# Rounds 2 and 3 of the spread of an expert's outputs in the second block's gate product

## The edit

In the matmul program rounds 0 and 1 stay after the gate product of block 0. Rounds 2 and 3 go from after the up product of block 0 to after the gate product of block 1. On VectorE their additions go from steps 8 and 9 (block 1, q 0 and 1) to steps 12 and 13 (block 1, q 4 and 5). The first and the last expert have the same code.

```diff
@@ VectorE, expert() @@
                     if j == 0 and q in (4, 5):
                         spread_add(NE * rnd, q - 4, e)
-                    if j == 1 and q in (0, 1):
-                        spread_add(NE * rnd, q + 2, e)
+                    if j == 1 and q in (4, 5):
+                        spread_add(NE * rnd, q - 2, e)
@@ TensorE, expert(), after the product b of block j @@
-                        if j == 0:
-                            if b == 0:
+                        if j < 2 and b == 0:
+                            if j == 0:
                                 pe.wait_ge(ye_lo_s, at(2 * NE * rnd + 1, e, 2))
                                 pe.wait_ge(pickT_read, at(NE * rnd + 1, e, 1))
-                            spread_round(NE * rnd, 2 * b, e)
-                            spread_round(NE * rnd, 2 * b + 1, e)
+                            spread_round(NE * rnd, 2 * j, e)
+                            spread_round(NE * rnd, 2 * j + 1, e)
                     if j == 1:
                         pe.wait_ge(spread_read, at(4 * NE * rnd + 4, e, 4))
```

## The program it belongs to

```python
def swiglu(x, wg, wu, wd):
    return (jax.nn.silu(x @ wg) * (x @ wu)) @ wd

def moe_swiglu(x, router, wg, wu, wd):
    b, s, d = x.shape
    t = x.reshape(b * s, d)                     # 256 x 1024
    logits = jnp.dot(t, router)
    top_v, top_i = lax.top_k(logits, TOP_K)     # 2 of 8
    top_w = jax.nn.softmax(top_v, axis=-1)
    combine = jnp.sum(jax.nn.one_hot(top_i, N_EXPERTS) * top_w[..., None], axis=1)
    out = jnp.zeros_like(t)
    for e in range(N_EXPERTS):                  # wg, wu: 1024 x 3584, wd: 3584 x 1024
        out = out + combine[:, e:e + 1] * swiglu(t, wg[e], wu[e], wd[e])
    return out.reshape(b, s, d)

h = h + moe_swiglu(rms_norm(h, ffn_norm_g[layer]), ...)
out = rms_norm(h, final_norm_g)
```

## Where the time went without the edit

| what | value |
|---|---|
| time, median of 3 runs | 1759.52 us |
| span of the profiled execution | 1757.3 us |
| TensorE matmul busy | 1676.2 us, 95% |
| VectorE busy | 1425.0 us, 81% |
| ScalarE busy | 1176.0 us, 67% |
| splits on VectorE (`wlo`, L638) | 882 x 1234 ns |
| additions to h in the loop (L956) | 32 x 745 ns |
| matmuls of the spread rounds (L1352) | 72 x 391 ns |
| share of TensorE in the chain that ended last | 80% |

### Profiler output for the unedited kernel

How to read it: one execution, slowest core, us unless ns; L and a number is a source line. 1 busy time by engine, 2 the same in 40 slices (tenths; PEclk the granted TensorE clock), 3 DMA queues, 4 the chain that set the end, 5 groups by cost and what they waited for, 6 DMA issues and landing times.

```text
span 1757.3 us, 28567 instructions
## 1 busy us (share of the span) xinstructions
PE 1676.2 (95%) x9458; PEld 1454.5 (83%) x9458; DVE 1425.0 (81%) x1706; ACT 1176.0 (67%) x1481; POOL 134.8 (8%) x107
## 2 busy tenths in 40 slices
PE   2899999999999999999999999999999999999997
PEld 2888998999898999788788788788788788788785
DVE  2699766555589976799899899898997997998996
ACT  2567654444466754578788787786886887887785
POOL 1144300000024420000000000000000000000001
PEclk7899999999999999999999999999999999999998
DMA  9954665666565456399899999999998998998992
GB/s 159 322 158 145 176 189 163 187 184 187 160 180 156 133 166 208 131 361 375 304 367 339 333 373 337 334 378 333 331 378 322 350 372 310 361 375 309 372 374 107
DMA packets 317163, 474.42 MB, mean 270 GB/s; under 512 B 14464, under 2 KB 161936, under 8 KB 317056
## 3 DMA queue, kind: packets, MB, share of 16 engines
q1 hardware_dynamic: 314752, 464.58, 76.3%
q0 software_dynamic: 2304, 8.61, 2.7%
HBM read 468.94 MB, written 4.19 MB: 269 GB/s over the span
## 4 chain that ended last, share of the span: by engine, by line
PE 80%; DVE 7%; ACT 5%; issue 4%; DMA 2%; SPq 0%; ACTq 0%; DVEq 0%
PE bank L1115 25%; PE bank L1117 25%; PE bank L1116 25%; ACT whi L377 4%; DVE wlo L638 2%; DMA raw<-in_w_in_dram 2%; PE bank L1367 1%; DVE cacc L747 1%; PE bank L1341 1%; PE bank L1224 1%; PE bank L1244 0%; SPq L262 0%; DVE h L956 0%; DVE root L669 0%; PE bank L1212 0%
## 5 line engine op out<-in xcount | busy, mean ns | idle before, releaser
L638 DVE TENSOR_TENSOR wlo<-raw,whi 128x1024 fp32r<-128x1024 f32 x882 | 1069.8, 1234 | 215.1 <-ACT whi L377 195.8
L377 ACT ACTIVATE whi<-raw 128x1024 fp32r<-128x1024 f32 x882 | 917.4, 1058 | 315.4 <-PE bank L1117 273.1
L1115 PE MATMUL bank<-whi,br_ab 128*128 128x512 f32 x968 | 381.5, 394 | 0.0
L1117 PE MATMUL bank<-whi,br_ab 128*128 128x512 f32 x968 | 377.2, 390 | 0.0
L1116 PE MATMUL bank<-wlo,br_ab 128*128 128x512 f32 x968 | 376.6, 389 | 0.0
L1115 PE MATMUL bank<-x_hi,whi 128*128 128x256 f32 x1056 | 303.2, 287 | 35.6 <-ACT stat L425 32.2
L1116 PE MATMUL bank<-x_lo,whi 128*128 128x256 f32 x1056 | 299.9, 284 | 0.0
L1117 PE MATMUL bank<-x_hi,wlo 128*128 128x256 f32 x1056 | 299.7, 284 | 0.0
L1115 PEld LDWEIGHTS bank<-x_hi,whi 128*128 128x128 f32 x1056 | 203.7, 193 | 39.3 <-DVE wlo L638 33.4
L1117 PEld LDWEIGHTS bank<-whi,br_ab 128*128 128x128 f32 x968 | 181.7, 188 | 38.5
L1115 PE MATMUL bank<-whi,br_c 128*128 128x512 f32 x528 | 208.4, 395 | 4.0 <-DVE wlo L638 3.9
(11 more groups left out here) (211 smaller groups left out, 1435.2 us busy)
## 6 DMA issues: line engine op xcount, KB each, us to landing
raw<-in_moe_w_gate_dram SPq DMA_DIRECT2D x224, 512.0 KB, 5.4
raw<-in_moe_w_up_dram SPq DMA_DIRECT2D x224, 512.0 KB, 5.7
raw<-in_moe_w_down_dram SPq DMA_DIRECT2D x224, 512.0 KB, 5.1
raw<-in_w_in_dram SPq DMA_DIRECT2D x104, 512.0 KB, 3.9
raw<-in_ffn_w_gate_dram SPq DMA_DIRECT2D x22, 512.0 KB, 3.8
raw<-in_ffn_w_up_dram SPq DMA_DIRECT2D x22, 512.0 KB, 3.8
raw<-in_ffn_w_down_dram SPq DMA_DIRECT2D x22, 512.0 KB, 3.5
raw<-in_w_out_dram SPq DMA_DIRECT2D x16, 512.0 KB, 3.9
```

What stands on the lines that cost most here:

```text
L377: act.activation(whi[:, u % SPLIT, :], raw[:, u % RAW, :], ACT.Copy).then_inc(hi_made, 1)
L638: dve.tensor_tensor(wlo[:, u % SPLIT, :], raw[:, u % RAW, :], whi[:, u % SPLIT, :], ALU.subtract).then_inc(lo_made, 1)
L1115: pe.matmul(out_ap, a[0], b[0], start=first, stop=False)
L1117: return pe.matmul(out_ap, a[1], b[0], start=False, stop=last)
```

## Expected

The prediction took TensorE to set the end of the experts' stage, waiting for VectorE at each expert's start. Two rounds laid bare, 8 x 0.91 = 7.3 us, on 1759.5 gave 1766.8 us, range 1763 to 1771 us.

## Measured

The edit cost 0.86% of the run time.

The kernel with rounds 2 and 3 in the second block's gate product took 1774.17 us (median of 5 runs, 1773.90 to 1775.79), against 1759.52 us before (5 runs, 1757.81 to 1761.04). The ratio is 1.0086, with a 95% interval from 1.0074 to 1.0098. The change costs 14.7 us by the medians.

A forecast was written before the change was run, and what follows sets the result against it.

The forecast's parts named there:

- The waits for the additions do not go away; they join the wait for the product.: Start of each expert: TensorE's two short waits (1.23 us) are added to its wait for VectorE's product of gate and up.
- It grows from 0.76 to about 2.9 us.: TensorE's wait for the gate and up product, before turning the first block's hidden values, grows from 0.76 to about 2.9 us.
- What was hidden beneath VectorE now runs where TensorE sets the pace, 8 x 0.91 = 7.3 us.: Four matmuls of rounds 2 and 3 now run after the turn, costing 0.91 us in each of 8 experts.
- The moved additions find room on VectorE in the second block.: Second block: the moved additions fit on VectorE, as its hidden values are turned only after four down product units.
- The sum is 7.3 us.: Whole change: 8 experts x 0.91 = 7.3 us added to 1759.5, giving 1766.8 us.
- The strongest way to the other side: the waits vanish, 1749.7 us.: Expert starts: VectorE's product comes early enough, waits of 0.17 and 1.06 us vanish, 9.8 us less; faster by over 0.2%: 0.05.

## Looking back

### Why the prediction missed

The prediction said 1766.8 us, in a range from 1763 to 1771; 1774.2 us was measured. The direction was right, the size was half of what came.

**Main cause.** The change does two things at the start of the experts. In each of the 8 it lays bare the four matmuls of the two moved rounds, which had run beneath VectorE's work (0.91 us per expert, 7.3 us in all). And it joins TensorE's short waits, and the time of the two rounds between them, into one wait for VectorE's product of gate and up, ahead of the four transposes that turn the hidden values ("the turn"): 3.47 us in six experts, 1.87 us in the first and 2.62 us in the last. Behind the wait of 3.47 us TensorE's granted clock fell in 5 of these six experts of the profiled run, from 1.00 to between 0.53 and 0.60 over the 3.6 us after (a mix of the full level of 2.4 GHz and the lower one of 1.2), which cost 1.6 us each time, 8.0 us in all. 7.3 + 8.0 = 15.3 us; the whole expert stage grew by 15.27 us. With the wait filled by 12 spare matmuls the clock stayed at 1.00 in all 8 experts and the kernel took 1764.9 us.

**"The waits for the additions do not go away; they join the wait for the product."** Right. The turn of the hidden values came 11.34 us behind the first spread round before and after. The product stands on VectorE behind the first two additions and the splits around them, and none of that moved. With the first two additions put behind the product as well, the wait fell from 3.47 to 2.16 us, and the kernel took 1757.5 us.

**"It grows from 0.76 to about 2.9 us."** The mechanism was right, the length was not: 3.47 us. The sum took the rounds at the distance of their starts (0.91 us for four). The idle times in the rows run from the end of a matmul, and the two pairs of matmuls, each alone between two waits, were busy for 0.73 and 0.74 us. 0.17 + 0.73 + 1.06 + 0.74 + 0.76 = 3.46 us. The prediction's own figure for how much earlier the unit in front comes, 2.7 us, gives the same: 0.76 + 2.7.

**"What was hidden beneath VectorE now runs where TensorE sets the pace, 8 x 0.91 = 7.3 us."** Right. With the two rounds made twice at the old place the kernel took 1759.3 us beside 1758.8 without; made twice at the new place the stretch from the moved rounds to the next transposes grew from 6.35 to 7.26 us in each expert, 0.91 for four more matmuls. (That kernel took 1782.1 us, 7.9 more than the changed one; 4.1 us more for the clock and 3.8 less ahead of the experts are in that.)

**"The moved additions find room on VectorE in the second block."** Right. TensorE waited for the product on VectorE 8 times in the expert stage, once per expert as before, and never for an addition.

**"The sum is 7.3 us."** This is the step that failed: a term was missing, the clock behind the longer wait, put at nothing without a reason and worth 8.0 us. The sum priced every matmul behind the wait at the distance that it has at full clock. The rows of the kernel before showed only full clock at the expert starts, but there the longest single wait was 1.06 us, so they were no evidence on a wait three times as long. The same trace had such evidence elsewhere: twice ahead of the experts TensorE waits for 3.01 us, and the granted clock over the 3.6 us behind is 0.53 and 0.57:

```profile
109.10 3.64 PE L1212 MATMUL bank<-wsT,v_sgu 128*128 128x128 f32 x16 [3.01 <-DVE v_sgu L785]
543.13 3.50 PE L1212 MATMUL bank<-wsT,v_sgu 128*128 128x128 f32 x16 [3.01 <-DVE v_sgu L785]
```

```profile
109.10:112.70 3.60, 3.60 (x17) 3.60 (x18) 3.60 (x3) 0.00 (x0) 1.07 (x1) 0.53 0.09 14
543.10:546.70 3.60, 3.57 (x18) 3.57 (x19) 3.60 (x3) 0.00 (x0) 1.10 (x1) 0.57 0.06 16
```

(The windows are as in the profile after; the figure third from the end is the granted clock.) A range that took these two rows as the sign of a fall behind each of the six long waits would have reached 1776 us, an estimate with the 1.6 us that a fall was later measured to cost. With 12 spare matmuls in the wait (2.8 us), and all else as in the changed kernel, the granted clock was 1.00 behind it in all 8 experts, and the time fell from 1774.2 to 1764.9 us (ratio to before 1.0042, where 7.3 us would be 1.0041), although useless work had been added. The expert stage, which leaves out what varies ahead of it, fell from 1018.8 to 1011.4 us. The Trainium skill, in "TensorE: Matmul & The Clock Gate", section "What's actually happening", says that the default state of this clock is throttled and that activity releases it, and it names two states, half rate and full rate. The trace agrees: the clock fell behind idle time and rose again while matmuls ran, and they started 0.43 us apart where it was down and 0.23 us apart where it was up.

**"The strongest way to the other side: the waits vanish, 1749.7 us."** It did not come about; the list of waits shows no wait for the additions any more, but 25.3 us for the product where 6.0 had been. Its price was also too high: 1.23 us of waiting for the additions stood in six experts only, with none in the first and 0.66 us in the last, 8.0 us in all and not 9.8.

What stays open: why the clock fell behind 5 of the 6 waits of 3.47 us in one run, behind all 6 and behind the last expert's 2.63 us in another (doubled rounds at the new place), and behind only one of six waits of 2.16 us in a third (the first two additions behind the product). No run tells what decides a single case.

### What to carry to other kernels

Work moved out of a stall saves nothing if the next instruction in program order waits for the same chain; ask what the engine meets next, and who sets the time of that. In this kernel work that lay beneath another engine's chain was free, and moved to where its own engine sets the pace it cost its full time; doubling it in place and at the new place shows which it is. Before joining several short waits of TensorE into a long one, look in the trace at hand for waits of that length elsewhere and read the granted clock behind them (here 0.53 and 0.57 behind two of 3.01 us), add the price of a fall (here 1.6 us each), and keep real work spread through the gap.

### What the runs showed of the hardware that was not expected

- The clock came down behind single waits of 3.47 us (5 of 6 in one profiled run, 6 of 6 in another) and, once, of 2.16 us. Ahead of the experts, over the profiled runs of all seven kernels, it came down behind 13 of 14 waits of 3.0 us. Behind the kernel's own waits of 1.06 and 0.76 us, with matmuls between them, it stayed at 1.00 at all expert starts.
- A fall at an expert start cost 1.6 us in 10 of 13 cases; in the changed kernel with doubled rounds three of the seven came out at 1.4, 1.4 and 2.84 us.
- A float32 matmul of 128 columns is two records in the trace, about 0.112 us apart; 24 such matmuls took 5.4 us.
- The instruction behind one of VectorE's additions (128x512) starts 0.08 us sooner than the addition's row says (0.66 against 0.745 us), so a chain is to be summed by starts.
